# The norm behind the mixer's projection, by chunks, and when the first expert's weights are loaded

**Profile.** One profiled execution on the slowest core, in us unless ns is written; L12 is line 12 of the kernel. 1 busy time (PEld: TensorE's weight loads), 2 busy tenths in 40 slices (PEclk: granted clock), 3 DMA queues, 4 the chain that ended last, 5 costly groups with the idle time before them and its releaser, 6 DMA issues.

```text
span 2711.8 us, 42861 instructions
## 1 busy us (share of the span) xinstructions
PE 2555.7 (94%) x18390; PEld 1677.9 (62%) x18390; DVE 930.7 (34%) x1985; ACT 584.0 (22%) x1167; POOL 149.9 (6%) x125
## 2 busy tenths in 40 slices
PE   7999999998999999999997679799999999999998
PEld 6866877887885887888876676333333333333333
DVE  1773363312287245322476543411111111111112
ACT  2100233301110123221245433211111111111112
POOL 0050000000032000000003220000000000000000
PEclk9999999999999999999999999799999999999999
DMA  6645232344455522345410002799999999999995
GB/s 231 213 160 216 93 124 96 122 155 158 156 201 177 180 93 94 124 142 192 165 58 4 4 4 94 311 426 428 428 428 428 428 428 428 428 428 428 428 428 250
DMA packets 135048, 636.11 MB, mean 235 GB/s; under 512 B 5136, under 2 KB 5408, under 8 KB 109152
## 3 DMA queue, kind: packets, MB, share of 16 engines
q1 hardware_dynamic: 133904, 629.78, 58.5%
q0 software_dynamic: 1008, 4.30, 0.4%
HBM read 633.01 MB, written 1.05 MB: 234 GB/s over the span
## 4 chain that ended last, share of the span: by engine, by line
PE 91%; DVE 3%; ACT 3%; issue 2%; DMA 1%; SPq 0%; ACTq 0%; DVEq 0%
PE bank L265 25%; PE bank L2567 17%; PE bank L2595 9%; PE bank L455 6%; PE bank L477 4%; PE bank L286 4%; PE bank L1332 4%; PE bank L1381 4%; PE bank L2529 2%; PE bank L2558 2%; PE bank L2515 2%; PE bank L1641 1%; PE bank L353 1%; PE bank L2587 1%; ACT hidT L2677 1%
## 5 line engine op out<-in xcount | busy, mean ns | idle before, releaser
L265 PE MATMUL bank<-hT,ring 128*128 128x256 f32 x3136 | 695.7, 382 | 12.9 <-DVE hT L706 12.9
L265 PEld LDWEIGHTS bank<-hT,ring 128*128 128x128 f32 x3136 | 597.0, 191 | 107.0 <-DVE hT L706 14.7
L2567 PE MATMUL bank<-ring,hsel 128*64 128x512 f32 x2112 | 462.3, 596 | 0.0
L2567 PEld LDWEIGHTS bank<-ring,hsel 128*64 128x64 f32 x2112 | 149.1, 137 | 311.7 <-issue 311.7
L2839 DVE TENSOR_SCALAR glu<-bank 128x256 f32<-128x256 f32 x66 | 28.0, 425 | 759.3 <-PE bank L2567 756.0
L2595 PE MATMUL bank<-ring,hidT 128*64 128x512 f32 x1024 | 226.8, 595 | 22.0 <-ACT hidT L2677 22.0
L739 DVE SCALAR_TENSOR_TENSOR a_buf<-v_pad,par,a_buf 128x256 f32<-128x256 f32 x480 | 215.8, 540 | 0.0
L1381 PE MATMUL bank<-ring 64*64 64x64 f32 (+1 forms) x5888 | 134.3, 222 | 43.0 <-issue 25.1
L2595 PEld LDWEIGHTS bank<-ring,hidT 128*64 128x64 f32 x1024 | 70.7, 137 | 156.0 <-issue 127.9
L1381 PEld LDWEIGHTS bank<-ring 64*64 64x64 f32 x5888 | 120.7, 134 | 54.7 <-issue 29.4
L2668 ACT ACTIVATE sig<-glu 128x256 f32<-128x256 f32 x66 | 27.5, 417 | 463.5 <-DVE glu L2839 463.5
(11 more groups left out here) (425 smaller groups left out, 2483.4 us busy)
## 6 DMA issues: line engine op xcount, KB each, us to landing
ring<-in_w SPq DMA_DIRECT2D x196, 2048.0 KB, 15.8
ring<-in_w_in SPq DMA_DIRECT2D x66, 2048.0 KB, 7.9
ring<-in_w_ada SPq DMA_DIRECT2D x12, 2048.0 KB, 8.0
ring<-in_w_ret_out SPq DMA_DIRECT2D x8, 2048.0 KB, 7.8
ring<-in_w_out SPq DMA_DIRECT2D x6, 2048.0 KB, 8.5
ring<-in_w_conv_out SPq DMA_DIRECT2D x4, 2048.0 KB, 8.5
ring<-in_w_attn_out SPq DMA_DIRECT2D x4, 2048.0 KB, 7.9
extra<-in_w SPq DMA_DIRECT2D x2, 2048.0 KB, 25.6
```

The lines of the kernel that those rows point to most:

```text
L265: mm = nc.tensor.matmul(out[:, j, :], w[:, k, col + j * P:col + (j + 1) * P], rhs[:, k, :], start=(k == 0), stop=(k == DC - 1))
L2567: mm = nc.tensor.matmul(half(flat[4 + b], side), g["hsel"][:, 2 * (j % 2) + k, j // 2, :], w[:, at:at + UNIT], start=False, stop=(j == 3 a ...
```

**Starting point.**

- kernel before, median of 3 (us): 2716.42
- the profiled execution, its own time (us): 2713.59
- span of its profile (us): 2711.8
- TensorE matmul busy (us, share): 2555.7, 94%
- VectorE busy: 930.7, 34%
- ScalarE busy: 584.0, 22%
- chain that ended last: TensorE, VectorE, ScalarE: 91%, 3%, 3%
- mean granted TensorE clock of the run: 0.989

**Computes.**

```python
mo, mo_c = token_mixer(...)                                          # its last step: @ w_out
x = layer_norm(DEEPNORM_ALPHA * x + gt1 * mo, ln1_g, ln1_b)
h = x * (1.0 + sc2) + sh2
f = moe_ffn(h, w_router, b_router, w1, b1, w2, b2)
x = layer_norm(DEEPNORM_ALPHA * x + gt2 * f, ln2_g, ln2_b)

def layer_norm(u, g, b):
    mean = jnp.mean(u, -1, keepdims=True)
    var = jnp.mean(jnp.square(u - mean), -1, keepdims=True)
    return (u - mean) * lax.rsqrt(var + LN_EPS) * g + b
```

**Patch.** The pairs' additions to the residual become one operation per chunk that reads the projection's result, with the residual scaled ahead of it by ScalarE. The sums with ones are placed between the pairs of the projection. Centring goes pair by pair straight from the sum in PSUM; the squares are made by ScalarE, pair by pair; the root has its function table asked for ahead. Scaling by the root and by `ln1_g` is one operation per chunk, and `ln1_b` is no longer added: it is folded into the bias of `h` and into the bias of the next residual, with two small vectors `folded` computed at the mixer's start. The loads of the first expert's later units no longer wait for `x_mixed`; they follow the wait for the projection's end (`mo_done` 4) that already stood ahead of unit 2.

```diff
@@ -1646,16 +1646,21 @@
     for i in range(4):
         project_out(i, range(NC, DC))
     pe.wait_ge(g["cat_ready"].sem, g["cat_ready"].at(None, 1))
+    def sums(i):
+        for c in (2 * i, 2 * i + 1):
+            pe.wait_ge(g["mo_out"].sem, g["mo_out"].at(None, c + 1))
+            mm = nc.tensor.matmul(g["bank"][0][:, 0, :], ones, g["xT"][:, c, :], start=(c == 0), stop=(c == DC - 1))
+        return mm
+
     for i in range(4):
         project_out(i, range(NC)).then_inc(g["mo_done"].sem, g["mo_done"].one())
-
-    pe.wait_ge(g["mo_out"].sem, g["mo_out"].at(None, 4))
+        if i:
+            sums(i - 1)
+    sums(3).then_inc(g["ln_sum"].sem, g["ln_sum"].one())
     for c in range(DC):
-        mm = nc.tensor.matmul(g["bank"][0][:, 0, :], ones, g["xT"][:, c, :], start=(c == 0), stop=(c == DC - 1))
-    mm.then_inc(g["ln_sum"].sem, g["ln_sum"].one())
-    pe.wait_ge(g["res_squared"].sem, g["res_squared"].at(None, 1))
-    for c in range(DC):
-        mm = nc.tensor.matmul(g["bank"][1][:, 0, :], ones, g["squares"][:, c, 0:T], start=(c == 0), stop=(c == DC - 1))
+        if c % 2 == 0:
+            pe.wait_ge(g["res_squared"].sem, g["res_squared"].at(None, c // 2 + 1))
+        mm = nc.tensor.matmul(g["bank"][1][:, 0, :], ones, g["res_sq"][:, c, :], start=(c == 0), stop=(c == DC - 1))
     mm.then_inc(g["ln_sum"].sem, g["ln_sum"].one())
 
 
@@ -1871,9 +1876,15 @@
             c = 2 * n + j
             ins = nc.scalar.activation(g["cat"][:, NC + c, :], g["bank"][n][:, j, :], ACT.Identity, bias=par("b_fno", c))
         ins.then_inc(g["f_c_out"].sem, g["f_c_out"].one())
+    nc.scalar.activation(g["xT"][:, :, :], g["xT"][:, :, :], ACT.Copy, scale=ALPHA).then_inc(
+        g["x_scaled"].sem, g["x_scaled"].one())
+    nc.scalar.activation(g["res_row"][0:1, 0:1], g["eps3"][0:1, 0:1], ACT.Sqrt)
+    for i in range(4):
+        act.wait_ge(g["x_centred"].sem, g["x_centred"].at(None, i + 1))
+        nc.scalar.activation(g["res_sq"][:, 2 * i:2 * i + 2, :], g["xT"][:, 2 * i:2 * i + 2, :], ACT.Square).then_inc(
+            g["res_squared"].sem, g["res_squared"].one())
     act.wait_ge(g["ln_sum"].sem, g["ln_sum"].at(None, 6))
-    nc.scalar.activation(g["lnrow"][:, 0, 0:T], g["bank"][1][:, 0, :], ACT.Sqrt, bias=g["eps2"][:, 0:1], scale=1.0 / D).then_inc(
-        
+    nc.scalar.activation(g["res_row"], g["bank"][1][:, 0, :], ACT.Sqrt, bias=g["eps3"][:, 0:1], scale=1.0 / D).then_inc(
         g["ln_root"].sem, g["ln_root"].one())
 
 
@@ -1888,6 +1899,8 @@
     g["bonus"] = g["iclr"][:, 0:4, :]
     g["fa"] = g["iclr"][:, 4:8, :].rearrange("p c (t w) -> p c t w", t=TC)
     g["spec"] = g["kk"][:, :, 0:T]
+    g["res_sq"] = g["m_k"].rearrange("p n (s t) -> p (n s) t", s=2)
+    g["res_row"] = g["m_r"][:, 0, :]
 
 
 def mixer_vector(dve, nc, g):
@@ -1906,7 +1919,11 @@
 
     norm_fold(dve, nc, g, 1)
     for a in (SC2,):
-        v.tensor_scalar(mod[:, a:a + DC, :], mod[:, a:a + DC, :], 1.0, None, ALU.add)
+        settle(v.tensor_scalar(mod[:, a:a + DC, :], mod[:, a:a + DC, :], 1.0, None, ALU.add))
+    ln1_b = mp[:, MIX_PAR["ln1_b"]:MIX_PAR["ln1_b"] + DC]
+    v.tensor_scalar(g["folded"][:, 1, :], ln1_b, ALPHA, None, ALU.mult)
+    settle(v.tensor_tensor(g["folded"][:, 0, :], ln1_b, mod[:, SC2:SC2 + DC, 0], ALU.mult))
+    v.tensor_tensor(g["folded"][:, 0, :], g["folded"][:, 0, :], mod[:, SH2:SH2 + DC, 0], ALU.add)
     norm_centre(dve, nc, g, 1)
     norm_fold_squares(dve, nc, g, 1)
     norm_scale(dve, nc, g, 1)
@@ -2250,36 +2267,25 @@
     v.tensor_tensor(g["cat"][:, 0:NC, :], g["yy"][:, 0:NC, :], g["yy"][:, NC:DN, :], ALU.add).then_inc(
         g["cat_ready"].sem, g["cat_ready"].one())
 
+    dve.wait_ge(g["x_scaled"].sem, g["x_scaled"].at(None, 1))
     for i in range(4):
         dve.wait_ge(g["mo_done"].sem, g["mo_done"].at(None, i + 1))
         for j in range(2):
             c = 2 * i + j
-            ins = v.tensor_scalar(squares[:, c, 0:T], g["bank"][2 + i][:, j, :], mod[:, GT1 + c, 0:1], None, ALU.mult)
-        ins.then_inc(g["init_dve"].sem, g["init_dve"].one())
-        dve.wait_ge(g["init_dve"].sem, g["init_dve"].now(None))
+            v.scalar_tensor_tensor(out=xT[:, c, :], in0=g["bank"][2 + i][:, j, :], scalar=mod[:, GT1 + c, 0:1], in1=xT[:, c, :],
+                                   op0=ALU.mult, op1=ALU.add).then_inc(g["mo_out"].sem, g["mo_out"].one())
+    dve.wait_ge(g["mo_out"].sem, g["mo_out"].at(None, DC))
+    dve.wait_ge(g["ln_sum"].sem, g["ln_sum"].at(None, 5))
+    for i in range(4):
         both = xT[:, 2 * i:2 * i + 2, :]
-        v.scalar_tensor_tensor(out=both, in0=both, scalar=ALPHA, in1=squares[:, 2 * i:2 * i + 2, 0:T], op0=ALU.mult,
-                               op1=ALU.add).then_inc(g["mo_out"].sem, g["mo_out"].one())
-    dve.wait_ge(g["ln_sum"].sem, g["ln_sum"].at(None, 5))
-    v.tensor_scalar(g["lnrow"][:, 1, 0:T], g["bank"][0][:, 0, :], 1.0 / D, None, ALU.mult).then_inc(
-        g["init_dve"].sem, g["init_dve"].one())
-    dve.wait_ge(g["init_dve"].sem, g["init_dve"].now(None))
-    v.tensor_tensor(xT[:, :, :], xT[:, :, :], row(g["lnrow"][:, 1, 0:T], DC), ALU.subtract).then_inc(
-        g["init_dve"].sem, g["init_dve"].one())
-    dve.wait_ge(g["init_dve"].sem, g["init_dve"].now(None))
-    v.tensor_tensor(squares[:, :, 0:T], xT[:, :, :], xT[:, :, :], ALU.mult).then_inc(
-        g["res_squared"].sem, g["res_squared"].one())
+        v.scalar_tensor_tensor(out=both, in0=row(g["bank"][0][:, 0, :], 2), scalar=-1.0 / D, in1=both, op0=ALU.mult,
+                               op1=ALU.add).then_inc(g["x_centred"].sem, g["x_centred"].one())
     dve.wait_ge(g["ln_root"].sem, g["ln_root"].at(None, 3))
-    v.reciprocal(g["lnrow"][:, 0, 0:T], g["lnrow"][:, 0, 0:T]).then_inc(g["init_dve"].sem, g["init_dve"].one())
-    dve.wait_ge(g["init_dve"].sem, g["init_dve"].now(None))
-    v.tensor_tensor(xT[:, :, :], xT[:, :, :], row(g["lnrow"][:, 0, 0:T], DC), ALU.mult).then_inc(
-        g["init_dve"].sem, g["init_dve"].one())
+    v.reciprocal(g["res_row"], g["res_row"]).then_inc(g["init_dve"].sem, g["init_dve"].one())
     dve.wait_ge(g["init_dve"].sem, g["init_dve"].now(None))
     for c in range(DC):
-        v.tensor_scalar(xT[:, c, :], xT[:, c, :], par("ln1_g", c), par("ln1_b", c), ALU.mult, ALU.add).then_inc(
-            g["x_part"].sem, g["x_part"].one())
-    dve.wait_ge(g["x_part"].sem, g["x_part"].at(None, DC))
-    dve.sem_inc(g["x_mixed"].sem, g["x_mixed"].one())
+        v.scalar_tensor_tensor(out=xT[:, c, :], in0=xT[:, c, :], scalar=par("ln1_g", c), in1=g["res_row"], op0=ALU.mult,
+                               op1=ALU.mult).then_inc(g["x_part"].sem, g["x_part"].one())
 
 
 
@@ -2411,7 +2417,6 @@
         if j == 2:
             sp.wait_ge(g["mo_done"].sem, g["mo_done"].at(None, 4))
         unit(0, j, g["slots"][j]).then_inc(landed(j).sem, landed(j).unit)
-    sp.wait_ge(g["x_mixed"].sem, g["x_mixed"].at(None, 1))
     for dst, what in (("grids", g["grids_dram"]), ("b2", g["b2_dram"][0]), ("b1", g["b1_dram"][0])):
         sp.dma_start(g[dst][:, :], what).then_inc(g["late_in"].sem, g["late_in"].one())
     for j in (3, 4, 5):
@@ -2445,7 +2450,7 @@
 
 def moe_pool(pool, nc, g):
 
-    pool.wait_ge(g["x_mixed"].sem, g["x_mixed"].at(None, 1))
+    pool.wait_ge(g["mo_done"].sem, g["mo_done"].at(None, 4))
     nc.gpsimd.memset(g["ye"][:, :], 0.0)
     nc.gpsimd.memset(g["selgT"][:, :], 0.0).then_inc(g["zeros_set"].sem, g["zeros_set"].one())
 
@@ -2627,7 +2632,7 @@
     for c in range(DC):
         act.wait_ge(g["x_part"].sem, g["x_part"].at(None, c + 1))
         ins = nc.scalar.activation(g["h3"][:, c, :], g["xT"][:, c, :], ACT.Identity, scale=g["mod"][:, SC2 + c, 0:1],
-                                   bias=g["mod"][:, SH2 + c, 0:1])
+                                   bias=g["folded"][:, 0, c:c + 1])
         if c % 2:
             ins.then_inc(g["h_made"].sem, g["h_made"].one())
     act.wait_ge(g["tiles_done"].sem, g["tiles_done"].at(None, 1))
@@ -2660,7 +2665,8 @@
     act.wait_ge(g["zeros_set"].sem, g["zeros_set"].at(None, 1))
     act.sem_inc(g["ye_out"].sem, 1)
     act.sem_inc(g["st_out"].sem, 1)
-    nc.scalar.activation(g["xT"][:, :, :], g["xT"][:, :, :], ACT.Copy, scale=ALPHA)
+    for c in range(DC):
+        nc.scalar.activation(g["xT"][:, c, :], g["xT"][:, c, :], ACT.Identity, scale=ALPHA, bias=g["folded"][:, 1, c:c + 1])
     turns = moe_turns(act, g)
     with act.Fori(0, turns) as t:
         for b in range(2):
```

More of the change, by code:

```diff
@@ L1069, in mixer_signals @@
         ("bonus_out", 4), ("cat_ready", 1), ("f_a", 4), ("f_a_out", 4), ("f_b", 2), ("f_b_out", 2), ("f_c", 2), ("f_c_out", 2),
-        ("mo_done", 4), ("mo_out", 4), ("res_squared", 1),
+        ("mo_done", 4), ("mo_out", DC), ("res_squared", 4),
     ):
@@ L2870, in moe_vector @@
                                op0=ALU.mult, op1=ALU.mult).then_inc(g["fin_scaled"].sem, g["fin_scaled"].one())
-INIT_DVE = 45
+INIT_DVE = 40
 def mixer_units(i):
@@ L2890, in program @@
```

(5 more changed lines are left out.)

**Effect.** The kernel needs nearly the same time, 0.33% less.

| | before | after |
|---|---|---|
| median (us) | 2714.72 (20 runs) | 2704.84 (20 runs) |
| lowest to highest (us) | 2710.98 to 2716.96 | 2700.63 to 2710.91 |
| ratio, 95% interval | | 0.9967 (0.9960 to 0.9973) |
| the profiled execution: its time, its span (us) | 2713.59, 2711.8 | 2700.63, 2698.8 |

The ratio stands for 9.0 us less (2714.72 x 0.0033), with an interval of 7.3 to 10.9 us; the two medians are 9.9 us apart. The profiled execution after is the fastest of its 20, so its span shows more, 13.0 us. Where its surplus comes from is part of the reading.

The account below looks back on a forecast made before the run. Between projection and router TensorE, VectorE and ScalarE take turns without overlap, and weight loads do not bind. The norm's 22.3 us become 11.4, 10.9 less, with about 0.5 coming back: 2705.5 us predicted, range 2699 to 2710.5.

Parts of the forecast that it names:

- The norm, 10.9 us off the chain: From the projection's end to the first scaled chunk, the new form takes 11.4 us in place of 22.3, removing 10.9.
- 0.5 us lost to three small operations at the mixer's start: At the mixer's start, three small operations with two waits give back about 0.5 us of the gain.
- the residual scaling in eight parts on ScalarE: Eight bias forms replace one pass, in front of the first sigmoid, which waits far longer; it costs nothing.
- The earlier loads only fill buffers: Weight loads start some 24 us sooner, in time free of transfers, and only fill buffers.
- The margin of the loads stays, as loads and TensorE both move by about 10 us: In the expert loop, the tightest unit lands an estimated 3.5 us ahead of use; both move about 10 us.
- The later low stretches of the clock may shift by a few us either way: After the variance sum, later stretches of low clock may move the time a few us either way.
- The other side: the clock at half from the router to the end of the first job: PE's sparse work keeps half clock there, adding about 18 us, ending at 2723 us; slower overall had chance 0.03.

**Why the prediction was right, and where steps missed.**

The main cause of the measured gain, 9.0 us (7.3 to 10.9), is the shorter chain of the norm. From the projection's first matmul to the end of the first scaled chunk it took 50.2 us before and 39.4 after, 10.8 less; it is 39.4 in all three profiles that have the new norm complete, and 50.1 with the old norm and the early loads. The 10.8 us are made up of:

| | before (us) | after (us) |
|---|---|---|
| projection's start to the last sum for the mean | 33.32 | 31.36 |
| from there to the first sum of squares | 5.16 | 1.51 |
| sums of squares | 6.67 | 3.74 |
| root and reciprocal | 2.32 | 2.31 |
| separate pass that normalises | 2.33 | 0 |
| first chunk scaled | 0.42 | 0.50 |

7.9 us of it are work that was shortened, overlapped or taken out. 2.9 us are TensorE's clock in the sums of squares: with a wait of 1.5 us ahead of them in place of 5.2 they run at full clock. Run the other way, the centring and squaring put back as whole passes and all else as after, the kernel took 2711.8 us, 6.9 over the kernel after (6.5 by the ratios, some 3 either way), and the sums were 6.14 us long behind 5.23 us of waiting, at a granted clock of 0.60.

The steps of the prediction, one by one:

- **The norm, 10.9 us off the chain.** Right: 10.8. The sum had 11.4 us from the end of the bare projection to the first scaled chunk, and it is 11.5 (39.42 less 27.91 for the projection alone). Behind the projection it had 1.0 us of chunk updates and 0.6 us of sums in turn; there stood 1.74 us of sums without a gap, as the sums of the pair before fill the time of the updates. What made this sum reliable is that the same form of norm stood at the end of the same kernel, with measured rows.
- **0.5 us lost to three small operations at the mixer's start.** Wrong: there is no such cost. In the mixer's input projection, behind them, the kernel after stood 0.14 us later than before (1353.31 against 1353.17 us at the same matmul), and at 1000 us, ahead of them, it had stood 0.18 us later. The operations were as long as foreseen, 0.17, 0.16 and 0.17 us at 1306.4 us, but the chain does not pass them. The 2705.5 us forecast is 2716.42 less 10.9, so it does not hold this term either; with it the sum is 2706.0. Nor does the chain pass the residual scaling in eight parts on ScalarE (1726.6 to 1729.9 us), as was said.
- **The earlier loads only fill buffers.** Right within the noise. With the early loads alone on the old norm the kernel took 2715.0 us against 2713.1 for the kernel before (ratio 1.0006, 0.9997 to 1.0016), and with the loads held back to the norm's end the new kernel took 2705.3, against 2704.8 (ratios to the kernel before 0.9971 and 0.9967, each good to about 0.001).
- **The margin of the loads stays, as loads and TensorE both move by about 10 us.** This step missed, without a cost in time so far. The loads were let go 24 us sooner, but the units ahead of them kept the transfers busy until 1707 us: what was filled is a gap of 14 us (1707 to 1721). The first units also started 3.5 us later (1700.0 for 1696.5), behind a later projection. So the last transfer ended 11.5 us sooner, at 2670.75 us for 2682.25 (the prediction had 2681), while TensorE came 13.0 us sooner. From the last transfer to the first use of the last job's second matrices it was 2.2 us before and 0.7 after, and the 3.5 us of lead that the prediction estimated for the tightest unit were gone: in the last job a weight load of TensorE stood 0.4 us late and was released by a landing unit, with 13.90 us for 13.88 in the matmuls. An execution with less time still between the projection and the last job would have to wait for weights.
- **The later low stretches of the clock may shift by a few us either way.** Right in kind. The part from the router to the first expert's second matrices took 46.3 us before and 42.4 after in the two profiles. In four more profiles it took 42.9 to 47.3, low and high with the old norm (42.9, 46.3) and with the new (42.4, 46.4), and low and high with early loads (42.4 and 47.3). With the later units loaded behind the norm it was high in both profiles (46.3 and 46.4), but the times give the early loads no gain. One profile of each kernel does not separate chance from cause here; chance is the likelier, since the profiled execution was the fastest of 20, and the 4.0 us aren't to be credited to the change.
- **The other side: the clock at half from the router to the end of the first job.** It came only in parts. The router's own matmuls ran at 0.50 and took 4.79 us (4.08 before, 3.92 at full clock when TensorE's waits were filled with spare matmuls); from 1716 to 1729 us TensorE had its full clock, and again from 1732.7 us in the first job.
- **The number.** That 2704.84 us lies 0.7 us from the 2705.5 forecast is in part luck. The forecast started from a median of 3 runs, 2716.42 us, and 20 runs put the kernel before at 2714.72, 1.7 us lower; the gain is 9.0 us by the ratio and 9.9 by the medians, in place of 10.9. The two differences offset each other.

The Trainium skill, "TensorE: Matmul & The Clock Gate", in "Part 1: The HAM clock gate", says that the monitor behind the clock runs freely and is not set back when a kernel starts, so that the same kernel meets its transitions at other places from run to run. By that rule the time from the router to the first expert's second matrices varies without a change in the kernel. The 42.4 to 47.3 us of the six profiles agree with it but do not test it, as they are of six different kernels. The same part of the page says of three kernels measured for it that the clock stood at one of two levels only; the steady stretches here show 1.00 and 0.50, and the values between are stretches with a transition in them.

What stays open: 9.0 us measured against 10.8 in the chain. 10.8 lies inside the interval (7.3 to 10.9), at its edge, and the medians are 9.9 apart. The pieces in front of and behind the norm vary by 3.5 and 4.9 us from profile to profile, which is enough to blur 1.8 us; whether the change costs something there on average was not settled. Nor was it settled what the early loads give in executions with full clock behind the norm. With the loads held back, the profile with 46.4 us behind the norm had no lead left at one unit of the last job, so that by an estimate an execution with 42.4 us there would wait up to 4.0 us for it.

**What to carry to other kernels.**

Where two engines hand a short chain back and forth, cut it into chunks so that each starts on the first piece, and look for the same form elsewhere in the kernel: its rows price the change to a tenth of a microsecond. Count TensorE's wait ahead of a group of matmuls twice: here 3.7 us more of waiting brought 2.4 to 2.9 us more of matmul time behind it. Before crediting a difference of a few microseconds between two profiles to the change, cut both chains at marks around it and see which piece it lies in; here 4.0 of 13.0 us lay in a piece whose work the change left as it was. And where transfers fill the whole loop behind the change, look at the end of the last one: that it comes sooner by as much as TensorE does has to be shown, and here it came 1.5 us short.

**What the runs showed of the hardware.**

- The granted clock fell from 1.00 to 0.50 while TensorE had matmuls back to back. With spare matmuls put into its waits the fall came at about 1726.5 us, busy 1.00 of 1.00 us in each slice, and the clock stayed low for some 10 us. All six profiles have such a fall behind the norm, 5 to 10 us into matmuls without a gap, and 3 to 10.5 us of half clock behind it. A wait of TensorE is thus not the only thing ahead of which it falls. In all six, the matmuls that ran at the fall or ended just ahead of it contract over 32 rows (in the kernel after from 1723.4 us on, but for 0.7 us; the fall came at about 1729); no run changed that, so what it has to do with the fall is open. The Trainium skill ("TensorE: Matmul & The Clock Gate", "HAM oscillation — how this bites in real kernels") gives the rule as avoiding idle gaps; the sums of squares agree with it (full clock behind 1.5 us of waiting, near half behind 5.2), this stretch does not.
- The mixer's recurrence, with thousands of small matmuls and no change in it, lies between places that were 0.1 us apart in the profiles before and after (1353 us) and the projection's start, which stood 3.5 us apart in six profiles (1667.6 to 1671.1 us). With the 4.9 us behind the norm that makes 8.4 us, of the size of the spread in the 20 runs after, 10.3 us from lowest to highest.
- Loads at 429 GB/s beside the norm did not slow the matmuls: 3.74 us for the sums of squares, 3.73 us for the same sums in the final norm of the kernel before, where no loads ran.
